# A two-layer hybrid trunk on eight cores: layer 1's MLP weights cast into the SBUF ring instead of in DRAM

**Profile.** One profiled execution on the slowest core, in us unless ns is written; L12 is line 12 of the kernel. 1 busy time (PEld: TensorE's weight loads), 2 busy tenths in 40 slices (PEclk: granted clock), 3 DMA queues, 4 the chain that ended last, 5 costly groups with the idle time before them and its releaser, 6 DMA issues.

```text
span 2599.9 us, 51201 instructions; the slowest of 8 cores (2570.8 to 2600.1 us)
## 1 busy us (share of the span) xinstructions
...
## 2 busy tenths in 40 slices
...
GB/s 163 184 144 179 137 192 188 199 214 180 174 240 169 212 196 228 243 243 270 190 153 244 250 140 138 140 144 163 143 152 136 191 140 128 162 280 287 303 274 236
DMA packets 123421, 503.78 MB, mean 194 GB/s; under 512 B 13824, under 2 KB 14352, under 8 KB 113936
## 3 DMA queue, kind: packets, MB, share of 16 engines
q1 hardware_dynamic: 101808, 420.04, 50.4%
q0 software_dynamic: 21344, 80.48, 21.7%
HBM read 505.24 MB, written 111.35 MB: 237 GB/s over the span
## 4 chain that ended last, share of the span: by engine, by line
PE 53%; DVE 16%; DMA 13%; issue 9%; ACT 5%; POOL 3%; DVEq 1%; SPq 0%; ACTq 0%; POOLq 0%
PE bank L1199 53%; DMA wf_s<-wbf 6%; DVE xc L1970 4%; DVE h L1970 2%; DMA wm_s<-wbf 1%; DMA hbx_s<-hin 1%; DVE xc L1967 1%; ACT L1544 1%; DMA gh_s<-Sng 1%; DVE h L1962 1%; DMA hbx_s<-hsp 1%; DVE Sx L1970 1%; DMA wm_s<-wts 1%; DMA Sng<-st_gh 1%; DVEq L715 1%
## 5 line engine op out<-in xcount | busy, mean ns | idle before, releaser
L1199 PE MATMUL bank<-hbx_s,wm_s 128*128 128x512 bf16 (+1 forms) x3040 | 625.7, 355 | 38.3 <-DMA wm_s<-wts 24.7
L1199 PE MATMUL bank<-hbm_s,wf_s 128*128 128x512 bf16 (+1 forms) x2560 | 519.8, 357 | 41.7 <-DMA wf_s<-wbf 18.6
L1199 PE MATMUL bank<-hid_s,wf_s 128*128 128x512 bf16 (+1 forms) x2560 | 502.8, 352 | 17.9 <-DMA wf_s<-wbf 11.4
L1199 PEld LDWEIGHTS bank<-hbx_s,wm_s 128*128 128x128 bf16 x3040 | 280.0, 100 | 315.3 <-issue 62.0
L1544 ACT ACT_TABLE_LOAD x266 | 341.3, 1283 | 68.8 <-PE bank L1199 33.3
L1199 PEld LDWEIGHTS bank<-hbm_s,wf_s 128*128 128x128 bf16 x2560 | 235.7, 101 | 277.7 <-issue 65.7
L1199 PEld LDWEIGHTS bank<-hid_s,wf_s 128*128 128x128 bf16 x2560 | 232.3, 99 | 257.0 <-issue 35.6
L1199 PE MATMUL bank<-yT_s,wm_s 128*128 128x512 bf16 (+1 forms) x1280 | 253.5, 358 | 29.4 <-POOL yT_s L2383 23.8
L1546 ACT ACTIVATE rl<-bank 128x512 f32<-128x512 f32 (+1 forms) x320 | 165.8, 533 | 180.9 <-PE bank L1199 168.9
L1962 DVE TENSOR_TENSOR hid_s<-bank,rl 128x512 bf16<-128x512 f32 (+1 forms) x256 | 147.4, 591 | 143.0 <-ACT rl L1546 139.8
L1970 DVE SCALAR_TENSOR_TENSOR xc<-u,pcol_s,xc 128x512 f32<-128x512 f32 (+2 forms) x288 | 190.5, 661 | 31.6 <-DVE xc L1970 1.4
(11 more groups left out here) (270 smaller groups left out, 4025.7 us busy)
## 6 DMA issues: line engine op xcount, KB each, us to landing
wf_s<-wbf SPq DMA_DIRECT2D x288, 512.0 KB, 6.2
wm_s<-wbf SPq DMA_DIRECT2D x284, 512.0 KB, 6.2
wbf<-wts POOLq DMA_DIRECT2D x68, 512.0 KB, 16.2
wf_s<-wts POOLq DMA_DIRECT2D x32, 512.0 KB, 11.8
wbf<-wf_s SPq DMA_DIRECT2D x32, 512.0 KB, 11.5
wm_s<-wts POOLq DMA_DIRECT2D x26, 512.0 KB, 10.3
wbf<-wm_s SPq DMA_DIRECT2D x26, 512.0 KB, 9.2
h<-hin SPq DMA_DIRECT2D x4, 2048.0 KB, 12.3
```

Source lines behind the costliest of these rows:

```text
L1199: return e.matmul(out, lhsT=lhsT, rhs=rhs, start=start, stop=stop)
```

**Timings so far.**

- median of 3 runs: 2607.87 us (2605.39 to 2615.45)
- profiled execution: 2599.9 us span on the page's core; cores 2570.8 to 2600.1 us
- TensorE / VectorE / ScalarE / GpSimd busy: 89% / 70% / 62% / 31%
- mean granted TensorE clock: 0.953 to 0.961 over the cores
- chain that ended last: TensorE 53%, VectorE 16%, DMA 13%, issue 9%, ScalarE 5%, GpSimd 3%
- DMA: 503.78 MB; hardware queue q1 50.4% and software queue q0 21.7% of 16 engines' span
- HBM: read 505.24 MB, written 111.35 MB

**Reference program.**

```
D_MODEL, BATCH, SEQ, DEPTH, DEC_BATCH, DEC_SEQ, N_META, D_FF = 1024, 8, 2048, 2, 128, 8, 16, 4096

def _trunk(h, segs, states, p):
    for layer in range(DEPTH):          # 0: SSD + RG-LRU mixer ("even"); 1: GLA + HGRN mixer ("odd")
        mixed, new_states = mixer(h)    # h @ w_in, convolutions, gates, chunked scans, @ w_out
        h = _layer_norm(ALPHA * h + mixed, p['ln1_g'][layer], p['ln1_b'][layer])
        h = _layer_norm(ALPHA * h + _sq_relu_mlp(h, p['mlp_w1'][layer], p['mlp_w2'][layer]),
                        p['ln2_g'][layer], p['ln2_b'][layer])

def _sq_relu_mlp(h, w1, w2):            # w1 1024 x 4096, w2 4096 x 1024
    return jnp.square(jax.nn.relu(h @ w1)) @ w2
```

**Patch.** Layer 1's 32 MLP pieces are no longer cast by `wc`. Pass 5 now casts them straight into the ring (`df`) as pass 0 does for layer 0, and stores each slot to `wbf` (`sf`); passes 6 to 9 read them from there. A slot of the ring in pass 5 is therefore free only when its products and its store are both done. The lists of all four engines and of SyncE and the list of PSUM banks are written anew; the items of TensorE, VectorE and ScalarE are the same ones.

```diff
-STORED_F = [q for q in range(F_PIECES)]
+STORED_F = [p * F_PIECES + q for p in (0, 5) for q in range(F_PIECES)]
...
-    if kind in ("dm", "df", "sm", "sf"):
+    if kind in ("dm", "sm"):
         return [0]
-    if kind in ("wm", "wf"):
+    if kind in ("df", "sf"):
+        return [0, 5]
+    if kind == "wf":
+        return [1, 2, 3, 4, 6, 7, 8, 9]
+    if kind == "wm":
         return [1, 2, 3, 4, 5, 6, 7, 8, 9]
...
     if kind == "wc":
-        return i < C_PIECES + F_PIECES
+        return i < C_PIECES
...
                         g, ring, depth = p * F_PIECES + i, wf, RF
                         piece = FIRST["b" if p < 5 else "d"] + i
-                        w.wait_ge(*(stored_f(i) if p < 5 else cast_done(C_PIECES + i)))
+                        w.wait_ge(*stored_f(i if p < 5 else 5 * F_PIECES + i))
                     for s, v in slot_free(kind[1], g):
                         w.wait_ge(s, v)
...
                 elif kind == "sf":
-                    g, piece = p * F_PIECES + i, FIRST["b"] + i
+                    g, piece = p * F_PIECES + i, FIRST["b" if p < 5 else "d"] + i
                     slot, s, v = wf_at(p, i)
                     w.wait_ge(s, v)
                     e.dma_start(out=wbf[piece], in_=slot[:, :]).then_inc(sem["sf%d" % (g % RF)], 16)
...
                 elif kind == "df":
-                    g, piece = p * F_PIECES + i, FIRST["b"] + i
+                    g, piece = p * F_PIECES + i, FIRST["b" if p < 5 else "d"] + i
                     for s, v in slot_free("f", g):
                         w.wait_ge(s, v)
                     e.dma_start(out=wf[g % RF][:, :], in_=wts[piece]).then_inc(sem["xf%d" % (g % RF)], 16)
```

Of the new lists, GpSimd's in pass 5 beside pass 6's mixer (before it held no `df` there, and 68 `wc` in layer 0 instead of 36), in its first part:

```diff
+c1.11.b hx.0 lsf.1 lsf.3 lsm.1 df.0 df.1 lsf.5 lsm.3 df.2 df.3
+lsf.7 lsm.5 lsm.7 c1.0.e c1.0.b c1.1.b c1.1.e c1.2.e c1.2.b df.4 df.5 df.6 df.7 df.8 df.9 df.10 df.11 c1.3.b c1.3.e df.12 c0a.4 df.13 c1.4.b c1.4.e
+df.14 df.15 c0a.5 df.16 c1.5.e df.17 c1.5.b c0a.6 df.18 c1.6.e c1.6.b df.19 df.20 c0a.7 c1.7.b df.21 c1.7.e df.22 c0a.8 df.23 c1.8.e df.24 c1.8.b
```

More of the change, by code:

```diff
@@ L215 @@
[L215 to L226, removed]
@@ new lines @@
+s3.2.i s1.3.x s3.2.y s1.5.g0 s2.3.u cv.9 s1.5.g1 s3.3.y z.4 s3.3.i z.5 s1.6.g0 s2.6.e s1.4.x cv.10 s2.4.u gn.0 cv.11 s1.6.g1 s1.5.x s3.4.y s1.7.g0
+s3.4.i cv.12 s1.7.g1 s2.5.u z.6 s3.5.y rg1.0.g0 s3.5.i cv.13 s2.7.e s1.6.x z.7 rg1.0.g1 s2.6.u s3.6.y rg1.1.g0 cv.14 s3.6.i s1.7.x s2.7.u s3.7.y
+rg1.1.g1 cv.15 rg1.0.r0 s3.7.i rg1.0.i0 cv.16 cv.17 gn.1 rg1.0.r1 rg1.0.i1 cv.18 rg1.1.r0 rg1.1.i0 rg1.1.i1 rg1.1.r1 cv.19 rg1.2.g1 rg1.3.g1 rg1.2.g0
+rg1.2.i0 rg1.2.r0 rg1.2.i1 rg1.2.r1 rg1.3.g0 rg1.3.i0 rg1.3.r0 rg1.3.i1 rg1.3.r1 dt.0 op.0 op.1 op.2 op.3 op.4 op.5 lsm.1.x op.6 cv.0 dt2.0.t op.7
@@ new lines @@
+s3.5.y p1.15 s1.7.g1 s1.7.g0 s3.5.i z.6 z.7 s2.7.e cv.13 p2.0 s1.6.x p2.1 s2.6.u s3.6.y p2.2 rg1.0.g0 s3.6.i s1.7.x rg1.0.g1 cv.14 s2.7.u s3.7.y
+rg1.1.g0 cv.15 rg1.0.r0 s3.7.i rg1.0.i0 cv.16 p2.3 p2.4 rg1.0.i1 rg1.0.r1 p2.5 rg1.1.r0 cv.17 rg1.1.i1 rg1.1.r1 gn.1 rg1.1.i0 rg1.1.g1 cv.18 cv.19
+p2.6 rg1.2.g0 rg1.2.r0 rg1.2.r1 rg1.2.i1 rg1.2.i0 rg1.3.g0 rg1.2.g1 rg1.3.g1 p2.7 rg1.3.r0 rg1.3.i0 p1.16 p1.17 rg1.3.r1 rg1.3.i1 p1.18 p1.19 dt.0
+p1.20 p1.21 p1.22 p1.23 p1.24 p1.25 op.0 op.1 op.2 op.3 op.4 op.5 lsm.0 lsm.1.s lsm.1.x lsm.3.x op.6 lsm.2 lsm.3.s op.7 lsm.4 s2.0.e lsm.5.s lsm.5.x
@@ new lines @@
+p2.12 lsf.0 lsf.1.x rg1.3.g1 rg1.3.g0 lsf.3.x rg1.3.r0 rg1.3.i0 rg1.3.i1 rg1.3.r1 p2.13 lsf.1.s lsf.2 p2.14 lsf.3.s lsf.5.x p2.15 lsf.4 lsf.5.s dt.0
+op.0 lsf.7.x op.1 op.2 op.3 lsf.6 lsf.7.s op.4 op.5 op.6 op.7 lsm.0 lsm.1.s lsm.1.x cv.0 lsm.2 lsm.3.x lsm.5.x cv.1 s2.0.e s2.1.e lsm.3.s s1.0.g0
+lsm.7.x lsm.4 cv.2 lsm.5.s cv.3 lsm.6 lsm.7.s dt2.0.t dt2.0.e z.0 s1.0.g1 cv.4 bt.0 cv.5 cv.6 cv.7 s1.1.g0 s1.1.g1 bt.1 p1.0 p1.1 p1.2 p1.3 cb.0 p1.4
+p1.5 p1.6 p1.7 s1.0.x cb.1 s1.2.g0 s1.2.g1 s1.1.x z.1 s3.0.y s2.0.u s2.1.u s2.2.e p1.8 s2.3.e p1.9 s3.0.i s1.3.g1 s3.1.y cv.8 p1.10 s3.1.i p1.11
@@ new lines @@
+s1.3.g0 p1.12 p1.13 z.2 s1.2.x p1.14 z.3 s3.2.y s2.2.u p1.15 cv.9 s2.4.e s1.3.x s3.2.i z.4 s2.3.u s1.4.g0 s1.4.g1 s1.5.g0 s3.3.y z.5 p2.0 s3.3.i
+s1.6.g0 s1.4.x s1.5.g1 cv.10 s2.5.e p2.1 s3.4.y s2.4.u z.6 gn.0 cv.11 s3.4.i s1.7.g0 s1.5.x s2.6.e s1.6.g1 p2.2 s3.5.y s2.5.u p2.3 z.7 s1.7.g1 s3.5.i
+p2.4 cv.12 s1.6.x rg1.0.g0 cv.13 s2.6.u rg1.0.g1 s3.6.y p2.5 s1.7.x s3.6.i s2.7.e p2.6 s2.7.u rg1.1.g0 s3.7.y p1.16 p1.17 s3.7.i rg1.1.g1 cv.14
+rg1.0.r0 p1.18 p2.7 rg1.0.i1 p1.19 rg1.0.i0 cv.15 p1.20 rg1.0.r1 p1.21 gn.1 cv.16 rg1.1.r0 rg1.1.i0 cv.17 rg1.1.r1 rg1.1.i1 p1.22 p1.23 p1.24 p1.25
@@ new lines @@
+p1.26 p1.27 cv.18 cv.19 p1.28 p1.29 p1.30 p1.31 rg1.2.g1 rg1.3.g1 rg1.2.g0 rg1.2.i1 rg1.2.r1 rg1.2.i0 rg1.2.r0 p2.8 p2.9 rg1.3.g0 rg1.3.r1 rg1.3.r0
+rg1.3.i1 rg1.3.i0 p2.10 lsf.0 p2.11 lsf.1.x lsf.1.s p2.12 p2.13 lsf.3.x p2.14 lsf.2 lsf.3.s p2.15 lsf.4 lsf.5.x lsf.5.s dt.0 lsf.6 op.0 lsf.7.x
+lsf.7.s op.1 op.2 s2.0.e sv.0.e op.3 op.4 op.5 cv.0 cv.1 lsm.0 s1.0.g1 s2.1.e cv.2 op.6 dt2.0.t dt2.0.e cv.3 lsm.1.s s1.0.g0 lsm.1.x lsm.3.x sv.1.e
+op.7 cv.4 bt.0 z.0 bt.1 lsm.5.x lsm.2 cv.5 lsm.3.s z.1 lsm.4 lsm.5.s lsm.6 cb.0 s3.0.i lsm.7.s sv.2.e cv.6 s1.1.g1 cv.7 cb.1 lsm.7.x s1.1.g0 s1.2.g1
@@ new lines @@
+c0b.0.g0 c0b.0.g1 c0b.1.v0 c0b.1.v1 c0b.1.g0 c2.1.k c0a.2.q c0b.1.g1 c3.0.u0 c3.0.u c2.1.s c0b.2.v1 c0a.2.k c3.1.u0 c3.1.u c0a.3.q c4.0.o0 c4.0.o
+c0b.2.v0 c5.0 p1.0 p1.1 p1.2 p1.3 p1.4 p1.5 p1.6 c0b.3.v0 c0b.3.v1 c4.1.o0 p1.7 p1.8 p1.9 c4.1.o p1.10 p1.11 c5.1 p1.12 p1.13 p1.14 p1.15 c2.2.s
+c2.2.k c0a.3.k c3.2.u0 c3.2.u c0a.4.k c0b.2.g0 p2.0 c2.3.k c2.3.s c0b.2.g1 c4.2.o0 c4.2.o c3.3.u0 c3.3.u p2.1 c5.2 p2.2 c0b.3.g0 c0b.3.g1 c0b.4.v0
+c2.4.k c4.3.o0 c4.3.o c0b.4.g0 c3.4 p2.3 c0a.5.k c0b.5.v0 p2.4 c5.3 c0a.6.k c0a.4.q c0a.5.q c0a.6.q c0b.5.g0 p2.5 c2.5.k c2.4.s p2.6 c2.5.s c3.5 c4.4
@@ new lines @@
+c0a.0.gk c0a.1.gk op.5 c0a.2.gk op.6 c0a.0.q c0a.0.k op.7 c2.0.k lsm.0 lsm.1.s lsm.3.x lsm.5.x c2.0.s lsm.2 lsm.3.s lsm.4 lsm.5.s c0b.0.v0 lsm.6
+lsm.7.x lsm.7.s c3.0.u c0b.0.g0 c0b.0.g1 su.0.a su.0.b su.0.c su.0.d su.1.a su.1.b su.1.c c0a.3.gk c0b.1.g0 su.1.d c0b.1.v0 c0a.1.q c0a.1.k c0a.2.k
+c0a.2.q c0b.1.g1 c4.0.o c2.1.k c0b.2.v0 c2.1.s c3.1.u c5.0 c0b.2.g0 su.2.a su.2.b c2.2.k c0a.3.k c2.2.s su.2.c su.2.d su.3.a su.3.b su.3.c su.3.d
+c0a.3.q p1.0 p1.1 c0b.3.v0 c4.1.o c0a.4.k p1.2 p1.3 c3.2.u c5.1 p1.4 c0b.2.g1 su.4.a su.4.b p1.5 su.4.c su.4.d p1.6 c2.3.k p1.7 c2.3.s p1.8 p1.9
@@ new lines @@
+c0b.7.g0 c0b.8.v0 c0b.8.g0 p1.27 c2.7.s p1.28 su.11.a su.11.b su.11.c su.11.d c5.6 p1.29 c0a.9.k c0a.9.q c2.8.k c4.7 c0b.9.v0 c0b.9.g0 c2.8.s c5.7
+p1.30 c0a.10.q p1.31 su.12.a su.12.b su.12.c c0a.10.k su.12.d p2.8 c4.8 c3.8 c2.9.s c2.9.k p2.9 c0a.11.k c5.8 c3.9 c0b.10.v0 c0b.11.v0 c0a.11.q
+su.13.a su.13.b su.13.c p2.10 su.13.d c2.10.k p2.11 c2.10.s c4.9 c0b.10.g0 lsf.1.x p2.12 c5.9 p2.13 p2.14 c0b.11.g0 p2.15 lsf.3.x c2.11.s c2.11.k
+su.14.a su.14.b lsf.0 lsf.1.s su.14.c c3.10 lsf.5.x su.14.d lsf.2 c3.11 lsf.7.x c4.10 lsf.3.s c5.10 lsf.4 lsf.5.s su.15.a lsf.6 c4.11 lsf.7.s su.15.b
@@ new lines @@
+c5.11 su.15.c su.15.d op.0 op.1 op.2 op.3 op.4 lsm.0 lsm.1.s lsm.1.x op.5 lsm.2 lsm.3.x lsm.3.s op.6 lsm.4 op.7 lsm.5.s lsm.5.x lsm.6 lsm.7.s lsm.7.x
+p1.0 p1.1 p1.2 p1.3 p1.4 p1.5 p1.6 p1.7 p1.8 p1.9 p1.10 p1.11 p1.12 p1.13 p1.14 p1.15 p2.0 p2.1 p2.2 p2.3 p2.4 p2.5 p2.6 p2.7 p1.16 p1.17 p1.18 p1.19
+p1.20 p1.21 p1.22 p1.23 p1.24 p1.25 p1.26 p1.27 p1.28 p1.29 p1.30 p1.31 p2.8 p2.9 lsf.0 p2.10 lsf.1.s lsf.1.x p2.11 lsf.2 p2.12 lsf.3.s lsf.3.x p2.13
+lsf.4 p2.14 lsf.5.s lsf.5.x p2.15 lsf.6 lsf.7.s lsf.7.x
@@ new lines @@
+ld.0 z.1 s1.1.d1 dt2.0.e cv.6 sl.5 s2.0.b s2.1.b0 s1.2.d0 s1.2.d1 s2.1.b s2.2.eb z.2 gn.0.q0 s2.2.b0 sl.6 cv.7 s1.3.d1 s2.3.eb gn.0.q1 z.3 sl.7 s2.2.b
+cv.8 s2.3.b0 s1.3.d0 s1.4.d1 s1.4.d0 s2.4.eb s2.3.b cv.9 gn.0.q2 z.4 s2.4.b0 sl.8 s1.5.d1 s1.5.d0 s2.5.eb z.5 gn.0.q cv.10 sl.9 gn.0.x s2.4.b cv.11
+s2.5.b0 s1.6.d0 s1.6.d1 s2.5.b s2.6.eb z.6 gn.1.q0 s2.6.b0 sl.10 cv.12 s1.7.d0 s2.7.eb s1.7.d1 gn.1.q1 s2.6.b z.7 s2.7.b0 sl.11 cv.13 rg1.0.e0
+rg1.0.e1 gn.1.q2 rg1.1.e0 cv.14 s2.7.b rg1.0.r0 rg1.0.i0 rg1.0.q0 gn.1.q rg1.1.e1 gn.1.x cv.15 rg1.0.r1 rg1.0.i1 cv.16 rg1.0.l0 rg1.0.q1 cv.17
@@ new lines @@
+rg1.0.w0 rg1.1.r1 rg1.1.i1 rg1.1.r0 rg1.1.i0 rg1.1.q0 rg1.0.l1 rg1.1.q1 rg1.0.w cv.18 cv.19 rg1.1.l0 rg1.1.w0 rg1.1.l1 rg1.2.i0 rg1.1.w rg1.2.e1
+rg1.2.r0 rg1.2.i1 rg1.2.r1 rg1.2.q0 rg1.2.q1 rg1.3.r1 rg1.3.i1 rg1.3.r0 rg1.3.e1 rg1.3.i0 rg1.2.l0 rg1.3.q1 rg1.2.l1 rg1.2.w0 rg1.2.w rg1.3.q0
+rg1.3.l1 rg1.2.e0 rg1.3.l0 rg1.3.w rg1.3.w0 rg1.3.e0 s2.0.b0 dt.0.d dt.0.te lsm.0 lsm.1 cv.0 dt2.0.t s2.0.eb sl.0 lsm.2 cv.1 lsm.3 s2.1.eb dt2.0.e
+s1.0.d1 cv.2 lnAm.0.t sl.1 lsm.4 lsm.5 s1.0.d0 cv.3 lsm.6 lsm.7 sl.2 cv.4 lnAm.0.e cv.5 sl.3 lnBm.0 lnBm.1 lnBm.2 cb.0 lnBm.3 z.0 lnBm.4 lnBm.5 lnBm.6
@@ new lines @@
+s1.4.d1 cv.9 p1.4 s2.2.b p1.5.r p1.5.s z.1 s2.3.b0 lnAf.0.e p1.6 s2.3.b p1.7.r gn.0.q1 p1.7.s p1.8 sl.8 p1.9.r lnBf.0 p1.9.s p1.10 lnBf.1 p1.11.r
+p1.12 p1.11.s s2.4.b0 lnBf.2 p1.13.r p1.14 p1.13.s lnBf.3 p1.15.r lnBf.4 p1.15.s s2.4.eb z.2 s1.5.d1 lnBf.5 lnBf.6 sl.9 s2.4.b lnBf.7 z.3 gn.0.q2
```

(38 more changed lines are left out.)

658 lines of the change are left out of this document (292 added, 366 removed), and 29 rows, old and new, of the table BANKS.

**Effect.** The kernel now needs 2.6% less time.

The kernel after takes 2542.67 us (median of 4 runs, 2539.22 to 2625.13); the kernel before took 2606.63 us beside it. The ratio is 0.9743, 95% interval 0.9715 to 0.9770: 2.6% faster, about 65 us. The 2625.13 us is an execution in which one die ran at a lower granted clock; every ratio here is taken without such executions. On core 2, the core of the rows before, the span went from 2600.1 to 2534.4 us.

The account below looks back on a forecast made before the run. The prediction took TensorE to bound the kernel, losing mostly in layer 0 beside nearly full DMA engines. From 2607.9 us it took 15 for DMA waits and 4 for the clock, added 5 for the ring: 2594 us, range 2564 to 2619.

Parts of the forecast that it names:

- TensorE bounds the kernel: Whole span: TensorE was taken as the bound, busy for 89% of it.
- layer 0 is where much of the loss lies: Layer 0: TensorE busy 88.6 and 83.8 of 100 us, against 97.7 around 1500 us in the first layer-1 MLP pass.
- the full DMA engines there: Layer 0: the 16 DMA engines nearly full, share 0.99 at 400 to 500 us and 0.86 at 700 to 800.
- The strongest case against: Pass 5: GpSimd stands at each ring slot, delaying mixer work and hbx_s; 9 us more lost per 100, 2620 us; slower 0.17.
- from 600 to 1200: Layer 0: about 118 us of DMA engine time for the 32 casts was to leave this stretch.
- Half of the waits on DMA: 300 to 1400 us: half of TensorE's 30.6 us waiting for hbx_s, wf_s and wm_s was to go, 15 us.
- The clock: Fewer falls of the clock were to gain about 4 us more.
- The slower ring: First layer-1 MLP pass: load 11.4 us plus store, about 20 us a turn; 5 us lost in the densest MLP runs.
- The DMA share: Between 1430 and 1720 us, the returning casts and 32 stores were to lift it from about 0.45 to about 0.85.

**Why the prediction was right in direction and wrong in size.**

The forecast was 2594 us, 14 us faster, with a range down to 2564; the kernel takes 2542.67, 65 us faster. Besides the two kernels, six others were timed. They combine two things: the lists (the order of work of every engine, "old" as in the kernel before, "new" as in the kernel after) and the casts from DRAM to DRAM that GpSimd's queue makes of layer 1's weights (36 pieces for the mixer and 32 for the MLP). The old places of the 36 are from 287 to 733 us, the new ones from 449 to 951 us. Where the 32 are not made, and the ring doesn't make them either, layer 1 reads layer 0's MLP weights, with the same loads and products. As ratios to the kernel before:

| DRAM casts during layer 0 | old lists | new lists |
|---|---|---|
| 68, old places | 1 | 1.0058 |
| 36, old places | 0.9950 | 0.9895 |
| 36, new places | 0.9915 | 0.9737 |
| 36, new places, and the other 32 in the ring in pass 5 (the change) | not tried | 0.9743 |
| 36, new places, and 32 more late (from about 950 to 1408 us) | not tried | 1.0113 |

**The main cause** is the three things together: 32 casts leave layer 0, the 36 that stay are spread over the room so won, and the lists of all engines are new. With DMA less loaded by 32 casts and all else held still the kernel gained 0.5%, with the 36 casts also spread 0.85%, with the new lists but all casts in place it lost 0.6%; together they give 2.6%. The spread of 36 casts is worth 1.6% under the new lists and 0.35% under the old.

Why only together, TensorE's waits from 300 to 1000 us show, in us by what ended them (core 2, and core 7 for the row marked so):

| lists, DRAM casts | DMA | VectorE and GpSimd | all |
|---|---|---|---|
| old, 68 (the kernel before) | 23.9 | 30.5 | 63.6 |
| old, 36 at the old places | 13.5 | 30.4 | 50.4 |
| old, 36 at the new places | 14.6 | 30.3 | 49.7 |
| new, 68 at the old places (core 7) | 54.7 | 6.2 | 69.3 |
| new, 36 at the old places | 37.8 | 9.0 | 55.5 |
| new, 36 at the new places | 3.2 | 7.9 | 23.1 |
| new, the same with the other 32 in the ring (the change) | 1.9 | 9.0 | 19.8 |

The new lists take some 21 us of waits for VectorE and GpSimd out of this stretch, wherever the casts stand. TensorE then gets to its loads sooner, and while the casts hold the DMA engines it waits there instead, for more than the kernel before did. Only with the casts thinned out are both kinds of waits nearly gone, 44 us of the 65. Over all eight cores the waits for VectorE and GpSimd are 27 to 31 us with the old lists and 5 to 13 with the new. With 34 casts between 300 and 700 us a load of the MLP ring landed in 13.7 us (old lists, 68 casts) and 13.8 (old, 36), with 31 in 9.5 (new, 36 at the old places), with 15 to 17 in 6.1 to 6.7 (old or new lists, 36 at the new places).

**What was right.** TensorE bounds the kernel, layer 0 is where much of the loss lies, and the full DMA engines there (share 0.93 to 1.00 from 300 to 700 us) are one reason: with all 68 casts back under the new lists nothing of the gain is left. The strongest case against, a pass 5 in which GpSimd stands at each slot of the ring and holds up its other work, came only in its first half: GpSimd stood 64.2 us for TensorE before its 32 loads, but TensorE waited neither for it nor for these loads, and was busy for 99.97 of 100 us from 1500 to 1600 us. (The 2620 us given for this case don't follow from its terms: 9 us per 100 over 270 us and nothing won in layer 0 make 2632.)

**The step that failed: the gain was priced as the removal of 32 casts alone, and the new lists were put at nothing.** The forecast took half of the 30.6 us in which TensorE waited for DMA from 300 to 1400 us, 15 us. As the price of the removal alone this is close: leaving the 32 casts out of the old lists measured 0.9950, 13 us. But the forecast took this for the whole change. It has no term for the new order of the engines, nor for the 36 casts that stay, though GpSimd's new list showed the first of them long after its place in the old one. Measured, the same removal under the new lists and new places gives 2.6%. The casts taken away stood from about 700 to 1006 us, not from 600 to 1200. The old list issues 34 casts between 300 and 700 us whether 68 or 36 are to be made, so taking away the last 32 leaves the worst stretch as it was (DMA share 0.98 to 1.00 from 400 to 700 us).

**"Half of the waits on DMA" was too small.** 26.7 of the 30.6 us went, and nearly as much again that the forecast had not counted: from 300 to 1000 us TensorE's waits for VectorE fell from 18.9 to 4.6 us and for GpSimd from 11.6 to 4.4. All waits together fell by 47 us over the span.

**The clock was mis-sized.** 4 us were forecast. TensorE stood still less, and the time given up to the lower of the two clock levels (1.2 GHz for 2.4) between 300 and 1000 us fell from 21 to 6 us, 15 us. Over the whole span, with pass 9 at a lower clock than before, it fell by about 8 us on core 2 (an estimate from the mean granted clocks 0.957 and 0.959). TensorE's busy time fell by 18 us for the same products; what made the rest of these 18 was not separated.

**The slower ring costs nothing that shows, in place of 5 us.** The load was sized at 11.4 us, from the loads of pass 0 (DMA share 0.57 to 1.00 over its time); the loads of pass 5 landed in 6.0 to 12.2 us with a median of 9.1. The DMA share rose to 0.87 and 0.89 from 1400 to 1600 us, as forecast, and TensorE waited for none of these loads: without the casts and stores of pass 5 the kernel measured 0.9737, with them 0.9743, the same within their intervals (which are wider than the 5 us forecast). A high share is no cost in itself. It cost much in layer 0 under the new lists at 0.97 to 1.00, as with the 32 casts made late in layer 0, where a load of the MLP ring took 20.9 us and TensorE waited 44.4 us for the ring.

**Other terms.** The change also gains 23 us between pass 5's and pass 9's load of activations (15 to 17 with the new lists and the 32 pieces not cast, 5 to 7 with the old) and gives 13 back in pass 9, which takes 382.2 us from its load to the last store for 368.9. The other kernels with new lists do so too (383.2 us without the ring's casts, 384.1 with the 36 casts at the old places, 381.2 with 32 late ones), those with old lists don't (373.8 with the 36 casts at the old places, 369.6 at the new). Which entries of the lists do it was not separated.

The Trainium skill, "DMA: Bandwidth & Descriptors", section "Issuing engines are not separate DMA queues", says that transfers started by different engines end up on the same 16 DMA engines and interleave there. By that rule GpSimd's casts slow SyncE's loads though they have a queue of their own; the traces agree, with 13.7 us to landing beside 34 casts in the kernel before and 6.2 beside 17 in the kernel after.

**What stays open.** The new lists are new in TensorE's, VectorE's, ScalarE's, GpSimd's and SyncE's order and in the PSUM banks at once, and were not taken apart: which entries take the waits for VectorE and GpSimd away is not known. They were also written for the kernel after, so some of what they lose with the casts at other places may be a lack of fit and not the crowd on the DMA engines. The cast into the ring under the old lists was not tried.
